# Down projections of the first feed-forward with the weights as the moving operand

### What is the reference?

```python
    h = rms_norm(r, g_mlp[i])
    r = r + jnp.square(jax.nn.relu(h @ w_up[i])) @ w_down[i]      # w_up (2048, 8192), w_down (8192, 2048)
    h = rms_norm(r, g_ple[i])
    r = r + jax.nn.sigmoid(h @ w_ple_gate[i]) * (p[i] @ w_ple_proj[i])
```

### What does the change do?

The four down rounds take their weights as units of 2 row tiles by 512 columns, not 4 by 256, with the activations as the stationary operand. The products come out with tokens on partitions. A round has four panels of eight units; VectorE copies (round 0) or adds (rounds 1 to 3) each panel into `FFN`, a buffer by token. In the last round each panel's sum is turned back by 8 transposes on TensorE during the next panel, the last of them behind the gate's first unit, and VectorE adds the result to `r`. So `r` is updated once and not four times, and no `cross` is copied in the down rounds. Two hooks of the gate move to later units.

```diff
-        sizes += [(f"up{r}", 8, 4), (f"down{r}", 8, 4)]
+        sizes += [(f"up{r}", 8, 4), (f"down{r}", 4, 8)]
...
-                with sp.Fori(0, 4) as it:
-                    for j in range(2):
-                        for u in range(4):
-                            load(at["down0"][1] + 64 * rnd + 8 * it + 4 * j + u, u,
-                                 W["w_down"][:, ds(rnd * KT + 4 * u, 4), ds(it * (2 * HPW) + j * HPW, HPW)])
+                with sp.Fori(0, 4) as c:
+                    for u in range(8):
+                        load(at["down0"][1] + 64 * rnd + 8 * c + u, u % RING,
+                             W["w_down"][:, ds(rnd * KT + 2 * u, 2), ds(c * WIDE, WIDE)])
...
+            def ffn_panel(rnd, c, j, after=None):
+
+                hp0, n0 = at["down0"]
+                for u in range(8):
+                    slot = u % RING
+                    pe.wait_ge(lo_ready, n0 + 64 * rnd + 8 * c + u + 1)
+                    if u == 0:
+                        pe.wait_ge(evacuated, XSLOTS + hp0 + 12 * rnd + c - 1)
+                    pe.wait_ge(hidden_ready, 8 * rnd + u + 1)
+                    for k in range(2):
+                        for t in range(2):
+                            kt, o = 2 * u + k, gp[:, 2 * j + t, :]
+                            x_hi, x_lo = A[:, kt, t * P:t * P + P], A[:, kt, TM + t * P:TM + t * P + P]
+                            hi, lo = whi[:, slot, k * WIDE:k * WIDE + WIDE], wlo[:, slot, k * WIDE:k * WIDE + WIDE]
+                            nc.tensor.matmul(o, x_hi, hi, start=kt == 0, stop=False)
+                            nc.tensor.matmul(o, x_hi, lo, start=False, stop=False)
+                            done = nc.tensor.matmul(o, x_lo, hi, start=False, stop=kt == KT - 1)
+                    done.then_inc(unit_used, 1)
+                    for f in (after or {}).get(u, ()):
+                        f()
+
+            def turn_ffn(c):
+
+                def f():
+                    pe.wait_ge(evacuated, XSLOTS + at["down3"][0] + c + 1)
+                    for h in (2 * c, 2 * c + 1):
+                        if h >= 4:
+                            pe.wait_ge(r_updated, 8 + h - 4 + 1)
+                        for m in range(2):
+                            for t in range(2):
+                                done = nc.tensor.transpose(xp[:, h % 4, m * T + t * P:m * T + t * P + P],
+                                                           FFN[:, t, (2 * h + m) * P:(2 * h + m) * P + P], ident[:])
+                        done.then_inc(turned, 1)
+                return f
...
-            with pe.Fori(1, 4) as rnd:
-                ffn_panels("up0", rnd, B, (r_ready, 0, 4))
-                ffn_panels("down0", rnd, A, (hidden_ready, 8 * rnd, 2))
-            body("gate", 0, B, (r_ready, 16, 4), {2: [lambda: column_sums(2)]}, grouped=3)
+            with pe.Fori(1, 3) as rnd:
+                up_panels(rnd)
+                ffn_panels(rnd)
+            up_panels(3)
+            for c in range(4):
+                ffn_panel(3, c, c % 2, {1: [turn_ffn(c - 1)]} if c else None)
+            body("gate", 0, B, (r_ready, 16, 4), {0: [turn_ffn(3)], 3: [lambda: column_sums(2)]}, grouped=4)
...
+            up(3)
+            n0 = at["down3"][1]
+            for c in range(4):
+                for u in range(8):
+                    take_hi(n0 + 8 * c + u + RING, n0 // RING + 2 * c + 1 + u // RING, u % RING)
+                    if c and u == 1:
+                        hi_of_r(8, B, "g_ple", 2 * c - 2)
+                        hi_of_r(8, B, "g_ple", 2 * c - 1)
...
+            def add_ffn(rnd, c, j):
+
+                hp0, n0 = at["down0"]
+                dve.wait_ge(unit_used, n0 + 64 * rnd + 8 * (c + 1))
+                o, products = FFN[:, :, ds(WIDE * c, WIDE)], gp[:, 2 * j:2 * j + 2, :]
+                if isinstance(rnd, int) and rnd == 0:
+                    nc.vector.tensor_copy(o, products).then_inc(evacuated, 1)
+                else:
+                    dve.wait_ge(evacuated, XSLOTS + hp0 + 12 * rnd + c)
+                    nc.vector.tensor_tensor(o, o, products, ALU.add).then_inc(evacuated, 1)
...
+            def add_turned(c):
+
+                for h in (2 * c, 2 * c + 1):
+                    rr = r[:, 2 * h:2 * h + 2, :]
+                    dve.wait_ge(turned, HEADS + h + 1)
+                    nc.vector.tensor_tensor(rr, rr, xp[:, h % 4, :].rearrange("p (m t) -> p m t", m=2), ALU.add).then_inc(r_updated, 1)
+                for h in (2 * c, 2 * c + 1):
+                    lo_of_r(8, B, "g_ple", h)
...
+            for c in range(4):
+                for u in range(8):
+                    take_lo(at["down3"][1] + 8 * c + u + RING, u % RING)
+                    if c and u == 1:
+                        add_turned(c - 1)
+                add_ffn(3, c, c % 2)
...
-            body("gate", 0, gate_tail, {2: [lambda: variance(2, 2, RMS_EPS)]})
+            body("gate", 0, gate_tail, {0: [lambda: add_turned(3)], 3: [lambda: variance(2, 2, RMS_EPS)]})
```

More of the change, by code:

```diff
@@ L172, in two_block_kernel @@
         F = area(0, KT, T)
-        FT = work[:, 0:2 * D].rearrange("p (a d) -> p a d", a=2)
+        FT = FFN = work[:, 0:2 * D].rearrange("p (a d) -> p a d", a=2)
         GT = r[:].rearrange("p k t -> p (k t)").rearrange("p (a d) -> p a d", a=2)
@@ L706, in _, with up_panels @@
             pe.wait_ge(ple_out, 8)
-            def ffn_panels(phase, rnd, M, ready, first_it=0):
-                hp0, n0 = at[phase]
+            def up_panels(rnd, first_it=0):
+                hp0, n0 = at["up0"]
                 with pe.Fori(first_it, 4) as it:
                     for j in range(2):
-                        step(hp0 + 16 * rnd + 2 * it + j, j, n0 + 64 * rnd + 8 * it + 4 * j, M, ready=ready)
-            body("up0", 0, B, (r_ready, 0, 4), grouped=0)
-            ffn_panels("up0", 0, B, (r_ready, 0, 4), first_it=1)
@@ L716, in _ @@
-            ffn_panels("down0", 0, A, (hidden_ready, 0, 2))
-            with pe.Fori(1, 4) as rnd:
-                ffn_panels("up0", rnd, B, (r_ready, 0, 4))
-                ffn_panels("down0", rnd, A, (hidden_ready, 8 * rnd, 2))
-            body("gate", 0, B, (r_ready, 16, 4), {2: [lambda: column_sums(2)]}, grouped=3)
+                        step(hp0 + 12 * rnd + 2 * it + j, j, n0 + 64 * rnd + 8 * it + 4 * j, B, ready=(r_ready, 0, 4))
+            def ffn_panel(rnd, c, j, after=None):
[17 more added lines that the diff above has]
+                        f()
@@ new lines, in ffn_panels @@
+            def ffn_panels(rnd):
+                with pe.Fori(0, 2) as it:
+                    for j in range(2):
+                        ffn_panel(rnd, 2 * it + j, j)
+            body("up0", 0, B, (r_ready, 0, 4), grouped=0)
+            up_panels(0, first_it=1)
+            ffn_panels(0)
+            with pe.Fori(1, 3) as rnd:
[4 more added lines that the diff above has]
+                ffn_panel(3, c, c % 2, {1: [turn_ffn(c - 1)]} if c else None)
@@ L1123, in _, with up @@
             nc.scalar.activation(root[:, T:TM], root[:, T:TM], ACT.Exp, scale=-0.5).then_inc(meta_act, 1)
-            def ffn1(rnd, last):
+            def up(rnd):
                 hp0, n0 = at["up0"]
@@ L1130, in ffn1 @@
                         convert(n, n0 // RING + 16 * rnd + 2 * it + j)
-                        take_cross(hp0 + 16 * rnd + 2 * it + j, j, n + 4)
+                        take_cross(hp0 + 12 * rnd + 2 * it + j, j, n + 4)
                         act.wait_ge(up_step, 16 * rnd + 4 * it + 2 * j + 2)
                         nc.scalar.activation(part(A, 0, 4 * it + 2 * j, 2), s[:, j, :, 0:T], ACT.Copy).then_inc(up_hi, 1)
[L1134 to L1141, removed]
-            with act.Fori(0, 3) as rnd:
-                ffn1(rnd, False)
-            ffn1(3, True)
+            with act.Fori(0, 3) as rnd:
+                up(rnd)
+                n0 = at["down0"][1]
+                with act.Fori(0, 8) as c:
+                    convert(n0 + 64 * rnd + 4 * c, n0 // RING + 16 * rnd + c)
+            up(3)
[6 more added lines that the diff above has]
+                        hi_of_r(8, B, "g_ple", 2 * c - 1)
             def gate_tail(it, j):
@@ L1152, in gated_high @@
             def gated_high(hp):
-                return lambda: hi_of_r(40, A, "mix_pre", hp, META)
-            body("gate", 0, gate_tail, {2: [lambda: root_of(2)], 4: [gated_high(0)]})
+                return lambda: hi_of_r(16, A, "mix_pre", hp, META)
+            body("gate", 0, gate_tail, {0: [lambda: hi_of_r(8, B, "g_ple", 6), lambda: hi_of_r(8, B, "g_ple", 7)],
+                                        3: [lambda: root_of(2)], 4: [gated_high(0)]})
             act.wait_ge(meta_step, 6)
@@ L1164, in _ @@
                 if u == 0:
-                    hi_of_r(40, A, "mix_pre", 5, META)
+                    hi_of_r(16, A, "mix_pre", 5, META)
             take_cross(hp0 + 6, 0, n + 4)
@@ L1171, in _ @@
                 if u == 0:
-                    hi_of_r(40, A, "mix_pre", 6, META)
```

(41 more changed lines are left out.)

### What does the profiler show before the change?

One profiled execution on the slowest core, in us unless ns is written; L12 is line 12 of the kernel. 1 busy time (PEld: TensorE's weight loads), 2 busy tenths in 40 slices (PEclk: granted clock), 3 DMA queues, 4 the chain that ended last, 5 costly groups with the idle time before them and its releaser, 6 DMA issues.

```text
span 2539.4 us, 42564 instructions
## 1 busy us (share of the span) xinstructions
PE 2521.8 (99%) x14605; PEld 2225.2 (88%) x14605; DVE 1721.6 (68%) x2097; ACT 1254.1 (49%) x1554; POOL 432.2 (17%) x291
## 2 busy tenths in 40 slices
PE   9999999999999999999999999999999999999998
PEld 8888888888888888888888899988888888888887
DVE  6568875587765565665667879985766556654665
ACT  6456555554544444444445554555654444444443
POOL 0034410002100000000002368973400000000001
PEclk9999999999999999999999999999999999999999
DMA  7655565665556555655565555536566556655654
GB/s 236 184 169 179 165 189 180 196 194 178 190 182 194 187 187 191 190 190 188 184 192 184 186 169 169 168 109 204 153 192 199 197 181 196 186 191 187 183 184 163
DMA packets 470967, 466.46 MB, mean 184 GB/s; under 512 B 14522, under 2 KB 441012, under 8 KB 470708
## 3 DMA queue, kind: packets, MB, share of 16 engines
q1 hardware_dynamic: 470336, 464.97, 58.8%
q10 hardware_dynamic: 546, 0.38, 0.1%
HBM read 463.20 MB, written 2.10 MB: 183 GB/s over the span
## 4 chain that ended last, share of the span: by engine, by line
PE 90%; DVE 8%; issue 1%; ACT 1%; POOL 0%; DMA 0%; DVEq 0%; POOLq 0%; ACTq 0%
PE gp L451 49%; PE gp L454 22%; DVE xp L1850 6%; PE gp L827 3%; PE gp L826 3%; PE gp L825 3%; PE gp L460 3%; PE gp L490 1%; PE gp L632 1%; PE gp L633 1%; PE gp L492 1%; PE gp L634 1%; PE xp L786 0%; DVE gp L1815 0%; DVE wlo L1434 0%
## 5 line engine op out<-in xcount | busy, mean ns | idle before, releaser
L1434 DVE TENSOR_TENSOR wlo<-stage,whi 128x1024 fp32r<-128x1024 f32 x809 | 1008.9, 1261 | 675.0 <-ACT whi L890 669.6
L890 ACT ACTIVATE whi<-stage 128x1024 fp32r<-128x1024 f32 x874 | 915.2, 1058 | 923.6 <-PE gp L454 593.0
L451 PE MATMUL gp<-A,whi 128*128 128x512 f32 x3968 | 1316.2, 393 | 0.3 <-DVE A L1541 0.3
L454 PE MATMUL gp<-A,wlo 128*128 128x256 f32 x3240 | 908.8, 280 | 0.0
L451 PEld LDWEIGHTS gp<-A,whi 128*128 128x128 f32 x3968 | 738.6, 188 | 161.7 <-DVE A L1541 0.7
L454 PEld LDWEIGHTS gp<-A,wlo 128*128 128x128 f32 x3240 | 610.5, 188 | 0.0
L451 PE MATMUL gp<-B,whi 128*128 128x512 f32 x1536 | 534.7, 394 | 0.0
L454 PE MATMUL gp<-B,wlo 128*128 128x256 f32 x1520 | 426.0, 280 | 0.0
L451 PEld LDWEIGHTS gp<-B,whi 128*128 128x128 f32 x1536 | 287.6, 187 | 65.8 <-ACT work L1113 0.2
L454 PEld LDWEIGHTS gp<-B,wlo 128*128 128x128 f32 x1520 | 287.2, 189 | 0.0
L1850 DVE SCALAR_TENSOR_TENSOR xp<-work,taps,xp 128x256 f32<-128x256 f32 x406 | 164.7, 519 | 1.8 <-PE xp L757 1.8
(11 more groups left out here) (326 smaller groups left out, 2163.2 us busy)
## 6 DMA issues: line engine op xcount, KB each, us to landing
stage<-in_w_in SPq DMA_DIRECT2D x160, 512.0 KB, 4.2
stage<-in_w_up SPq DMA_DIRECT2D x128, 512.0 KB, 3.8
stage<-in_w_down SPq DMA_DIRECT2D x128, 512.0 KB, 3.5
stage<-in_ffn_w_gate SPq DMA_DIRECT2D x88, 512.0 KB, 4.5
stage<-in_ffn_w_up SPq DMA_DIRECT2D x88, 512.0 KB, 4.4
stage<-in_ffn_w_down SPq DMA_DIRECT2D x88, 512.0 KB, 4.6
stage<-in_conv_w_in SPq DMA_DIRECT2D x64, 512.0 KB, 4.0
stage<-in_w_o SPq DMA_DIRECT2D x32, 512.0 KB, 4.5
```

Source lines behind the costliest of these rows:

```text
L451: nc.tensor.matmul(bank.rearrange("p (a t) -> p a t", a=2), hi, both_parts(M, kt), start=first, stop=False)
L454: done = nc.tensor.matmul(bank[:, T:2 * T], lo, M[:, kt, 0:T], start=False, stop=last)
L890: nc.scalar.activation(unit_homes(n, slot)[0], stage[:, slot, :], ACT.Copy).then_inc(hi_ready, 1)
L1434: nc.vector.tensor_tensor(lo, stage[:, slot, :], hi.bitcast(F32), ALU.subtract).then_inc(lo_ready, 1)
```

### How fast was the old version?

| | |
|---|---|
| time, median of 3 runs (lowest to highest) | 2540.98 us (2540.88 to 2542.02) |
| profiled execution, its span | 2541.27 us, 2539.4 us |
| TensorE matmul busy | 2521.8 us, 99% of the span |
| TensorE weight load busy (overlaps) | 2225.2 us, 88% |
| VectorE, ScalarE, GpSimd busy | 68%, 49%, 17% |
| chain that ended last, by engine | TensorE 90%, VectorE 8%, issue 1%, ScalarE 1% |

### What was expected?

TensorE was taken to bound the kernel where the change acts. Down rounds -8.4 us, transposes +3.3 and the wait for the last panel's sum +0.9 gave -4.2 us: 2536.8 us, range 2534.4 to 2539.4.

### Faster or slower?

About level: a run takes 0.24% more time than it did.

The changed kernel takes 2547.36 us (median of 10 runs, 2546.49 to 2547.89) and the kernel before, timed beside it, 2541.01 us (2540.44 to 2542.14). The ratio is 1.0024, 95% interval 1.0016 to 1.0032: slower by 6.4 us, where 4.2 us faster had been forecast. The profiled execution after took 2546.49 us with a span of 2544.7 us, so it lies at the low end of its runs; the two spans differ by 5.3 us.

What follows compares the result with a forecast made beforehand.

Steps and rivals of the forecast that it cites:

- The saving in the down rounds: Four down rounds on TensorE: 12 products of 512 per unit replace 8 of 512 and 8 of 256, saving 8.4 us.
- the equation of the new rounds with the second feed-forward's down round: Each new down round was priced like the second feed-forward's first: 87.08 us for 32 units, against 89.18 before.
- The 32 transposes that turn the sums back: Work added on TensorE, priced from sixteen transposes that took 1.67 us: 3.3 us.
- The wait for the last panel's sum: Last turn, behind the gate's first unit: sum ends 3.66 us after the last product, unit covers 2.79; about 0.9 lost.
- No wait followed it for the last low parts of `r`: Rest of the chain after the last turn: two more gate units, 5.6 us, cover the adds and low parts; no wait.
- The way named for a slower outcome: Last round: additions to r and low parts delay weight conversion, three panels each lose a unit's 2.79 us, giving 2545.2 us.

### Why was the prediction wrong?

The forecast was 4.2 us faster and the measurement 6.4 us slower, a miss of 10.6 us. Two steps of the forecast failed, worth about 5.1 and 4.6 us. In what follows a pair is two products with the weights stationary, 512 columns for the high weights and 256 for the low ones; this is the old form. In the new form the activations are stationary and 512 columns of weights move.

- **Main cause: the up rounds that the change leaves alone run slower behind the new down rounds.** The forecast took the time of every phase that the diff does not touch as fixed. The second, third and fourth up round went from 88.75 to 90.44 us each, 5.07 us together, with TensorE never idle and the clock granted in full. Runs turned this on and off. In the kernel before, twelve products in the new form added ahead of the second up round made that round 90.44 us, while the third, with nothing added, stayed at 88.75. In the changed kernel one old-form pair (0.34 us, over row tile 0 of `A`) added ahead of the fourth up round made it 88.76 us, while the third, with nothing added, stayed at 90.44. So the rate of such a stream depends on what TensorE did just before it, and it held for the whole round of 256 pairs. How the products ahead of a stream set its rate was not found.
- **The saving in the down rounds was mis-sized: 8.4 us forecast, 3.8 us got** (three turns of 0.79 us taken off the last round). The step that failed is the equation of the new rounds with the second feed-forward's down round, 87.08 us for 32 units. That one reads its stationary activations from `B`, at 512 elements per row tile with the low part 256 behind the high; the new ones read `A`, at 544 with the low part 272 behind. The first three took 88.12 to 88.16 us. With the hidden activations laid out in the same buffer as `B` has them they took 87.05 to 87.07 us, and the kernel 2543.28 us in place of 2547.36. The mechanism (fewer, longer products for the same columns) was right; the size was that of another layout. Whether the pitch or the distance of the low part does it was not separated.
- **The 32 transposes that turn the sums back: about right.** 3.3 us forecast; 3 x 0.79 + 0.85 = 3.22 us measured. Not in the forecast is that the first product behind a turn takes 1325.12 - 1324.80 = 0.32 us to the next one, where 0.23 is usual: about 0.09 us more for each of the four turns.
- **The wait for the last panel's sum: right.** About 0.9 us forecast; 0.79 us of idle TensorE ahead of the last turn. No wait followed it for the last low parts of `r`.
- **The way named for a slower outcome did not happen.** It had weight conversion fall behind in the last round and three panels lose 2.79 us each. The panels between the turns ran at 22.12 and 22.13 us, against 88.12 / 4 = 22.03 us in the first round, and the slower first product behind a turn is that difference. The time came out slower for another reason.
- **The sum nearly closes.** With the activations laid out as in `B` and one old-form pair ahead of the second, third and fourth up round the kernel took 2538.92 us, ratio 0.9991 (interval 0.9981 to 1.0001) to the one before. The forecast of 2536.8 us plus three pairs of 0.34 us is 2537.8 us, so about 1.1 us is left. The products behind the turns are 0.4 us of it; no run assigns the rest.

The trace of before held the hint. These are the first product of its first up round, the first behind that round's opening unit, the gate's first product, the column sums behind the gate's third unit, the first product behind its fourth unit, and the first behind the gate:

```profile
671.00 2.11 PE L451 MATMUL gp<-B,whi 128*128 128x512 f32 x8
...
673.89 0.40 PE L451 MATMUL gp<-B,whi 128*128 128x512 f32 x1
...
1384.47 0.39 PE L451 MATMUL gp<-B,whi 128*128 128x512 f32 x1
...
1392.79 0.60 PE L517 MATMUL xp<-acc,ones_r 128*128 128x256 f32 x2
...
1396.43 0.40 PE L451 MATMUL gp<-B,whi 128*128 128x512 f32 x1
...
1475.59 0.29 PE L739 MATMUL gp<-A,whi 128*128 128x272 f32 x1
```

The first up round comes behind two float32 column sums. Its opening unit is taken in two passes (all high products, then all low ones) and took 2.89 us; the other 248 pairs took 761.53 - 673.89 = 87.64 us, 353.4 ns each, where the later rounds have 346.7. The gate changes rate inside: its first 24 pairs took 1392.79 - 1384.47 = 8.32 us, 346.7 ns each, and the 224 pairs behind its column sums and its one unit in two passes took 1475.59 - 1396.43 = 79.16 us, 353.4 ns each. Both rates were there to be read before the change. Two float32 products added ahead of the fourth up round of the kernel before made that round 90.53 us as well, without a unit in two passes.

### What carries over to other kernels?

When a change is priced by a twin elsewhere in the kernel, compare not only shape and count but the layout of each operand; here 544 elements per row tile with the low part at 272, against 512 and 256, cost 1 us in 88. On a kernel whose TensorE is never idle, compare the interval between products in the phases that were not changed as well. Two phases with the same instructions but different times in the trace of before are a sign that the rate may depend on what precedes them.

### What did the runs show of the hardware?

- A stream of float32r pairs (512 and 256 columns, weights stationary, rows of `B` moving) has two steady rates here, 346.7 and 353.3 ns a pair (88.75 and 90.44 us over 256), both at a granted clock of 1.00. Which one a round takes was set by the products just ahead of it: slow behind twelve products with the weights moving and behind two float32 products; fast behind a whole old down round and behind one pair over row tile 0 of `A`. Pairs over row tiles 0 to 2 on one PSUM bank left it fast; over row tile 1 alone, 0 to 1, 0 to 3 and 0 to 7, slow; eight pairs over row tiles 0 to 3, two for each with the bank changing, fast. A pair over `B` left it slow. The rule behind this list was not found.
- A stream of 512-column float32r products with the weights moving, each with its own load of stationary rows, runs at 226.7 ns a product when those rows lie 512 elements apart with the low part at 256, and at 229.5 ns with 544 and 272.
- The Trainium skill, page "TensorE: Matmul & The Clock Gate", section "Wait — 56ns, not 53.3ns?", gives 215.7 ns start to start for back-to-back products of 512 columns at the full clock, which is 512 / 2.4 GHz = 213.3 ns and about 2.5 ns more, and calls that rest a fixed cost per matmul. The trace does not agree for these float32r streams: at 226.7 or 229.5 ns, 13.4 or 16.2 ns are left over the 213.3 ns, and the rest changes with the layout of the stationary operand, so it isn't fixed here.
